# Eleven small constant and parameter loads moved from the sync engine's queue to the scalar engine's

**Profile.** How to read it: one execution, slowest core, us unless ns; L and a number is a source line. 1 busy time by engine, 2 the same in 40 slices (tenths; PEclk the granted TensorE clock), 3 DMA queues, 4 the chain that set the end, 5 groups by cost and what they waited for, 6 DMA issues and landing times.

```text
span 2427.4 us, 25183 instructions
## 1 busy us (share of the span) xinstructions
PE 2120.1 (87%) x8612; PEld 1434.8 (59%) x8612; DVE 1445.7 (60%) x2070; ACT 518.8 (21%) x1030; POOL 745.6 (31%) x766
## 2 busy tenths in 40 slices
PE   4899999999999899989978787877888777878796
PEld 3788888888999899878533333333333333333342
DVE  5734655547886646567665566646666666566433
ACT  1011331333333323322211111111111222112111
POOL 0000010110110000005666555554554555444441
PEclk7899999999999999999998988988898888888898
DMA  9975675754996646668999999999999999999995
GB/s 331 386 243 193 218 235 174 252 200 162 355 365 241 236 139 235 208 233 319 400 422 421 422 422 422 422 422 422 422 421 421 422 421 422 422 422 422 421 411 215
DMA packets 216148, 809.70 MB, mean 334 GB/s; under 512 B 24825, under 2 KB 45969, under 8 KB 149521
## 3 DMA queue, kind: packets, MB, share of 16 engines
q0 software_dynamic: 92160, 604.02, 61.1%
q1 hardware_dynamic: 123920, 204.77, 24.7%
HBM read 806.64 MB, written 2.10 MB: 333 GB/s over the span
## 4 chain that ended last, share of the span: by engine, by line
PE 49%; DMA 18%; DVE 17%; issue 9%; POOL 5%; ACT 1%; SPq 1%; DVEq 0%; POOLq 0%; ACTq 0%; PEldq 0%
PE ps L540 49%; DMA front<-in_peer_u,arena 14%; DVE front L1678 3%; DVE arena L1678 3%; DMA arena<-in_peer_u,arena 2%; POOL arena L491 1%; DMA front<-in_w_ada 1%; DVE arena L1237 1%; POOL arena L499 1%; POOL front L491 1%; SPq L336 1%; POOL front L499 1%; DVE arena L1586 1%; DVE arena L1589 1%; POOL arena L479 1%
## 5 line engine op out<-in xcount | busy, mean ns | idle before, releaser
L540 PE MATMUL ps<-arena 128*128 128x512 f32 (+4 forms) x2190 | 658.6, 455 | 135.5 <-ACT arena L1076 80.2
L540 PE MATMUL ps<-front,arena 128*128 128x512 f32 (+1 forms) x1344 | 633.9, 630 | 120.6 <-ACT arena L1076 113.8
L540 PEld LDWEIGHTS ps<-arena 128*128 128x128 f32 (+1 forms) x2190 | 389.3, 206 | 394.6 <-issue 267.0
L540 PEld LDWEIGHTS ps<-front,arena 128*128 128x128 f32 x1344 | 273.8, 206 | 474.8 <-issue 354.8
L1678 DVE CUSTOM_DVE_ANT_0 arena<-arena 128x2048 f32<-128x2048 f32 x120 | 274.0, 2292 | 281.3 <-DMA arena<-in_peer_u,arena 280.9
L540 PE MATMUL ps<-arena,front 128*128 128x256 f32 (+1 forms) x1888 | 424.4, 384 | 8.7 <-DVE front L1464 4.9
L540 PEld LDWEIGHTS ps<-arena,front 128*128 128x128 f32 x1888 | 362.0, 196 | 61.7 <-DVE front L1464 5.0
L1678 DVE CUSTOM_DVE_ANT_0 front<-front,arena 128x2048 f32<-128x2048 f32 x120 | 273.7, 2292 | 187.1 <-DMA front<-in_peer_u,arena 186.1
L1385 DVE TENSOR_TENSOR split_ring<-front,split_pada 128x2048 fp32r<-128x2048 f32 x72 | 165.0, 2292 | 127.7 <-ACT split_pada L984 127.3
L1064 ACT ACTIVATE arena<-arena 128x4 f32<-128x4 f32 x64 | 13.3, 207 | 972.9 <-DVE arena L1658 880.5
L479 POOL COPY arena<-arena 128x4 uint32 (+1 forms) x122 | 81.9, 671 | 374.0 <-PE ps L540 373.7
(11 more groups left out here) (235 smaller groups left out, 2227.7 us busy)
## 6 DMA issues: line engine op xcount, KB each, us to landing
front<-in_w_in SPq DMA_DIRECT2D x68, 1024.0 KB, 5.9
arena<-in_w_ada POOLq DMA_DIRECT2D x128, 512.0 KB, 5.9
front<-in_w_ada SPq DMA_DIRECT2D x64, 512.0 KB, 8.1
front<-in_w_rnn_out SPq DMA_DIRECT2D x16, 1024.0 KB, 5.6
front<-in_w_mla_out SPq DMA_DIRECT2D x16, 1024.0 KB, 5.1
front<-in_w_o SPq DMA_DIRECT2D x16, 1024.0 KB, 5.1
front<-in_peer_wq SPq DMA_DIRECT2D x13, 1024.0 KB, 5.5
arena<-in_w_ukv SPq DMA_DIRECT2D x16, 512.0 KB, 5.6
```

What stands on the lines that cost most here:

```text
L540: return pe.matmul(o, l, r, start=start, stop=stop, skip_group_check=True, **k)
```

**Old kernel.**

| what | value |
|---|---|
| time, median of 3 runs | 2426.51 us (2425.12 to 2427.43) |
| the profiled execution's own time | 2429.11 us |
| its span | 2427.4 us |
| PE busy | 2120.1 us (87%) |
| DVE busy | 1445.7 us (60%) |
| ACT busy | 518.8 us (21%) |
| hardware-issued DMA queue | 204.77 MB, 24.7% of 16 engines' span |
| chain that ended last | PE 49%, DMA 18%, DVE 17%, issue 9% |

**Computes.**

```python
c_act = jax.nn.silu(c)
mod = c_act @ w_ada[l] + b_ada[l]
sh1, sc1, gt1, sh2, sc2, gt2 = [m[:, None, :] for m in jnp.split(mod, 6, axis=-1)]
h = x * (1.0 + sc1) + sh1
proj = h @ w_in[l]
```

**Modification.** The eleven loads keep their order, data, destinations and semaphores. They are issued on ScalarE's queue ahead of its first activation, and the sync engine's program starts with the load of x.

```diff
         @block.sync
         def _(sp):
-            sp.dma_start(cst, t["cst"]).then_inc(in_cst, 16)
-            for o, n in ((0, "c"), (16, "q_norm_g"), (20, "kv_norm_g")):
-                r = rows[n]
-                sp.dma_start(arena[o:o + r.shape[0], W + 9344:W + 9472], r).then_inc(in_par, 16)
-            sp.dma_start(arena[0:64, W + 9216:W + 9344], conv_rows).then_inc(in_par, 16)
-            for i, n in enumerate(("conv_b", "b_rg_a", "b_rg_x", "rg_lambda")):
-                sp.dma_start(arena[64 + 16 * i:80 + 16 * i, W + 9216:W + 9344], rows[n]).then_inc(in_par, 16)
-
-            sp.dma_start(stC, rows["b_ada"]).then_inc(in_par, 16)
-            pos = t["positions"]
-            sp.dma_start(pt[0].bitcast(I32), bass.AP(pos.tensor, pos.offset, [[0, P], [1, S]])).then_inc(in_pos, 16)
             sp.dma_start(xin[:, :, :], t["x"][0].rearrange("(t p) c -> p t c", p=P)).then_inc(in_x, 16)
...
         def _(act):
             me = Chain(act, act_s)
             A = act.activation
+            act.dma_start(cst, t["cst"]).then_inc(in_cst, 16)
+            for o, n in ((0, "c"), (16, "q_norm_g"), (20, "kv_norm_g")):
+                r = rows[n]
+                act.dma_start(arena[o:o + r.shape[0], W + 9344:W + 9472], r).then_inc(in_par, 16)
+            act.dma_start(arena[0:64, W + 9216:W + 9344], conv_rows).then_inc(in_par, 16)
+            for i, n in enumerate(("conv_b", "b_rg_a", "b_rg_x", "rg_lambda")):
+                act.dma_start(arena[64 + 16 * i:80 + 16 * i, W + 9216:W + 9344], rows[n]).then_inc(in_par, 16)
+
+            act.dma_start(stC, rows["b_ada"]).then_inc(in_par, 16)
+            pos = t["positions"]
+            act.dma_start(pt[0].bitcast(I32), bass.AP(pos.tensor, pos.offset, [[0, P], [1, S]])).then_inc(in_pos, 16)
             act.wait_ge(cols_ok, 1)
```

**Predicted.** Loads were taken to set the pace at the head; 5.17 us of issuing moved from ahead of x, less 1.2 to 2 us for the small loads' transfer, gave 2426.5 - 4 = 2422.5 us, range 2419.5 to 2426.5 us.

**Outcome.** The kernel needs nearly the same time, 0.14% less.

The changed kernel took 2424.11 us (median of 20 runs, 2419.30 to 2426.94), the kernel before 2426.35 us (20 runs, 2423.87 to 2431.78). The ratio is 0.9986, with a 95% interval of 0.9980 to 0.9992: a gain of 3.4 us, between 1.9 and 4.9 (the two medians lie 2.24 us apart, inside that interval). The profiled execution took 2424.30 us and has a span of 2422.6 us, against 2427.4.

What follows compares the result with a forecast made beforehand.

Steps and rivals of the forecast that it cites:

- A gain just over 0.2%: Whole kernel: faster by over 0.2% (4.85 us), given a chance of 0.33.
- the loads set the pace at the head: Head: VectorE waits 9.92 us for w_ada, starting at 18.40 us; transfers hold 360 to 415 GB/s only after about 9 us.
- the shift is carried whole: Behind the head: TensorE, VectorE and the gathers hang together, so a shift at the head reaches the end whole.
- 1.2 to 2 us are lost to the small loads' own transfer: Head: small loads take 1.2, perhaps 2 us from x and w_ada; first w_ada lands 3.2 to 4.0 us earlier.
- the constants would be there "perhaps at 9 us": Head: constants come after 7.03 us, perhaps at 9; sigmoid ends near 11, ahead of w_ada at about 14.5, costing nothing.
- The way to the other side: Head: small loads served late, c not activated before about 21 us, kernel about 2429 us; slower by over 0.2%: 0.07.

**Why the prediction was right in its sum, and where a step missed.**

**The main cause.** The kernel got faster because the 16 DMA engines start on large transfers 5.17 us earlier (x is issued at 0.89 us instead of 6.06), and 3.8 to 4.2 us of that reach VectorE's first work on `w_ada`, which in two traces of the changed kernel starts at 14.61 and 14.18 us, and in the first trace of the kernel before at 18.40 (in a second one at 18.10). Nothing measured behind it takes the shift up. The time fell from 2426.35 to 2424.11 us in 20 runs of each, ratio 0.9986 (0.9980 to 0.9992), and by a ratio of 0.9979 (0.9970 to 0.9988) on another occasion (11 runs against 27); both intervals hold 3.8 us, 0.16%.

**The forecast.** 2422.5 us was expected, between 2419.5 and 2426.5, with 0.60 on a change of less than 0.2%. The measured 2424.11 us lies in the range and the change is within 0.2%. The gain of 4 us was the right size: 3.79 us at the head in the first pair of traces, 3.92 in the second pair, and 3.4 us in the total time. A gain just over 0.2%, which had a chance of 0.33, is not ruled out: the repeat measured 0.21%.

**That the loads set the pace at the head** held for VectorE's start and not for what follows: of its first 16 steps on `w_ada` the last 14 run without a wait and take 18.87 us before and after, so there VectorE sets the pace, and the 390 GB/s that the prediction read as the rate of the loads is 512 KB in each of its steps of 1.35 us. The forecast did not suffer, as a step of the same length moves whole with its start.

**That the shift is carried whole** was only argued in the prediction. With two more loads of 2 MB ahead of x, VectorE's start moved by 9.2 to 9.6 us and the end by 9.8 us (2432.61 against 2422.82 us).

**That 1.2 to 2 us are lost to the small loads' own transfer** held in kind, and its size is partly luck. The loss at VectorE's start was 5.17 - 3.79 = 1.38 us, inside the range. But it is the rest of two shifts that the prediction did not see: x landed 5.6 us earlier (10.1 instead of 15.7 us), more than the 5.17 us of issuing, and the wait from x to the first `w_ada` grew by 1.8 us. The prediction counted 0.48 MB of small loads "and some more", where there were 0.66 MB, which is 1.7 us at 390 GB/s. With 0.40 MB of them put off to 42 us, the first two loads of `w_ada` were there at 12.2 us instead of 14.5 or 14.1 us, 1.9 to 2.3 us earlier, where those bytes would be 1.0 us; with 0.40 MB more, VectorE started 0.7 to 1.1 us later, at 15.29 us. In the changed kernel the rate fell to 162 GB/s at about 11 us with the DMA engines busy, and with the 0.40 MB put off it stayed at 346 or more from 10 us on: the small loads cost more than their bytes, which the prediction's "perhaps 2 us with their small pieces" allowed for. The Trainium skill, "DMA: Bandwidth & Descriptors", section "Issuing engines are not separate DMA queues", says that transfers issued by the scalar, sync and gpsimd engines run on the same 16 DMA engines and interleave, and that several issuing engines save only issue time, usually small beside the transfer. This case agrees on the sharing: 0.40 MB more or less on the scalar queue moved the loads of the sync queue. On the size it shows a place where issue time is not small: eleven loads of 0.66 MB took 5.17 us to issue, and in the three slices from 1.5 to 6 us the kernel before moved 182, 120 and 18 GB/s where the changed one moved 132, 366 and 412.

**That the constants would be there "perhaps at 9 us"** missed. They were there at 11.58 us, 4.55 us later than the 7.03 us of before, where the prediction had about 2; and the activated c followed at 12.86 us, where it had 11. I had allowed for the bytes and not for the time that a small load takes once large ones are under way: the last of them, `b_ada`, was issued at 5.38 us and was usable 6.2 us later, against 7.03 - 5.13 = 1.9 us in the kernel before. It took 5.6 us with x first on one and the same queue, and 9.2 us (14.51 - 5.36) with two more loads of 2 MB ahead of x, so it goes with what else is under way and not with the queue that it stands in. That small pieces take turns with large ones would explain it; no run shows the turns. It cost nothing, as the first `w_ada` came later still, but the margin was 1.59 us of waiting and not the 3.5 us of the prediction. With fewer bytes at the head the margin was gone, and c became what VectorE waits for.

**The way to the other side** was that c comes too late. It is a real mechanism: with 0.40 MB of the small loads put off, c was what VectorE waited for, as `w_ada` was there at 12.2 us and c activated only by 13.7 us. But the constants would have had to be another 8 us late (c was activated by 13.03 us) to put the start back to the 21 us that it named.

**What the prediction did not separate** is order from queue. With x put first on the sync queue and no load moved to the scalar one, VectorE started at 15.34 us and the kernel took 2423.99 us (ratio 0.9989, 0.9980 to 0.9998). So 3.06 us of the head's 3.79 come from x standing ahead of the small loads, and the second queue adds 0.7 to 1.2 us, where repeats of one kernel differ by 0.3 to 0.4 us. What it adds is seen in the slice from 9 to 10.5 us: with everything on one queue the rate fell to 146 GB/s there, and with two queues it was 358.

**How a pair of traces misleads here.** The lead of the changed kernel was 3.79 us at the head, 7.07 at 320 us and 8.33 at 756 us. A second trace of the same program had 4.22, 5.06 and 5.18, and against a second trace of the kernel before 3.92, 3.85 and 3.90. The one step that was followed is TensorE's granted clock: 32 products took 8.84 us where it stood at 0.50 from 297 to 300 us, and 7.15 us where it stood at 1.00. In the second trace of the changed kernel they took 8.66 us, without any change of the program, so the step is no part of the change's effect. The other steps of the lead were not followed.

**What to carry to other kernels.**

At the start of this kernel the DMA engines had little to do until x was issued (18 GB/s from 4.5 to 6 us), and the issue time (0.25 to 0.64 us for each small load, 0.45 us for the 2 MB of x) was time in which they stayed so. Issue first the large transfer that the pace depends on, then the small ones that are needed soon after; try that order on one queue before a second one, and check when the last small load is usable once the engines are full. For a change of a few microseconds, compare the first point of the traces where the two programs do the same again, and hold back with everything later until a repeat of each kernel has shown how far it drifts against itself.

**What was not expected of the hardware.**

- In the kernel before, the granted clock of TensorE fell to 0.50, its 1.2 GHz level, although TensorE was busy for all of the 3 us ahead (3.00 of 3.00, clock 0.95, from 294 to 297 us). It can fall in one execution of a program and not at the same group in another: the same 32 products took 8.66 and 7.15 us in two traces of the changed kernel. What TensorE did right ahead of the group was sixteen products of one column each, in 1.95 us; the program has them ahead of the group in every one of these traces. The Trainium skill, "TensorE: Matmul & The Clock Gate", section "Part 1: The HAM clock gate (the "warmup" mystery)", says that the gate goes by how busy TensorE has lately been; here the busy share of the profile, 3.00 of 3.00 us ahead of the fall, does not tell when it falls.
- Small loads on a queue of their own do not overtake the large loads of another: `b_ada` was usable 6.2 us after its issue (5.38 to 11.58 us), and 5.6 us after it with x and all small loads on one queue (5.70 to 11.29 us). Fewer bytes on its own queue did not help either: with 0.26 MB on the scalar queue instead of 0.66 MB it again took 6.2 us (6.05 to 12.21 us).
- Small loads can keep the DMA engines busy at under half of their rate: 162 and 205 GB/s with a busy share of 0.8 to 0.9 from 11 to 12 us in the changed kernel, 386 and 381 GB/s in the same slices with 0.40 MB of the small loads put off. Why is left open.
